# Attention scores with bf16 masks, two heads issued in turn on the two row halves, and bias products behind

## The edit

The masks and the chunk rows become bf16. In `scores` the products are issued in another order: the short tile's first half; then the long tile's key products of all heads, the two halves in turn, then their masks likewise; then the wait on `pe_pair` and the short tile's second half; then, for c, all bias products, those of the long tile first. The short tile's key products set the start flag on the first head of a bank region only. The bank of the short tile is now complete last, so `nmaxes` takes it last. In `values` two heads, which write the two halves of the output's partitions, are issued in turn for each key tile.

```diff
@@ -135,10 +135,10 @@
 
     place[0] = mix_base
     hankel = sb("hankel", [P, 8, S])
-    mask_a1 = sb("mask_a1", [P, S])
-    mask_c1 = sb("mask_c1", [P, S])
-    mask_t0 = sb("mask_t0", [P, P])
-    chunk_l = sb("chunk_l", [P, P])
+    mask_a1 = sb("mask_a1", [P, S], BF16)
+    mask_c1 = sb("mask_c1", [P, S], BF16)
+    mask_t0 = sb("mask_t0", [P, P], BF16)
+    chunk_l = sb("chunk_l", [P, P], BF16)
     flip = sb("flip", [P, P])
     invw = sb("invw", [P, 2, S])
     pool_w = sb("pool_w_sb", [P, 2, 2, P])
@@ -954,8 +954,8 @@
         def nmaxes(l, kind):
             bk = [bank[5], bank[6], bank[7]] if kind == "a" else [bank[0], bank[1], bank[3]]
             o = 20 if kind == "a" else 36
-            for b in range(3):
-                dve.wait_ge(sc_ps[kind], 3 * l + b + 1)
+            for done, b in enumerate((1, 2, 0)):
+                dve.wait_ge(sc_ps[kind], 3 * l + done + 1)
                 n = 4 if b == 0 else 2
                 at = o + (0 if b == 0 else 2 + 2 * b)
                 r = V.tensor_reduce(small[:, at:at + n], bk[b][:, :].rearrange("p (h k) -> p h k", h=n), AX.X, ALU.max,
@@ -1366,35 +1366,67 @@
             return r
 
         def scores(l, kind):
+
             bk = [bank[5], bank[6], bank[7]] if kind == "a" else [bank[0], bank[1], bank[3]]
-            for t in range(TT):
-
-                m, ranges = ((mask_t0, [(64, 128)]) if t == 0 else
-                             (mask_a1, [(0, 128), (192, 256)]) if kind == "a" else (mask_c1, [(192, 256)]))
+            masked = {0: (mask_t0, [(64, 128)]),
+                      1: (mask_a1, [(0, 128), (192, 256)]) if kind == "a" else (mask_c1, [(192, 256)])}
+
+            def head(pair, n):
+                return 2 * pair + n if kind == "a" else 2 * n + pair
+
+            def key_part(t, pair, n, first):
+                rows = slice(HD * pair, HD * pair + HD)
+                b, c, _ = score_at(kind, t, head(pair, n))
+                w = P * (t + 1)
+                q, k = (q_a[rows, n, :], k_a[rows, :]) if kind == "a" else (q_c[rows, n, :], k_c[rows, n, :])
+                return T.matmul(bk[b][:, c:c + w], q[:, t * P:t * P + P], k[:, 0:w], start=first, stop=False,
+                                skip_group_check=True)
+
+            def mask_part(t, pair, n, span):
+                rows = slice(HD * pair, HD * pair + HD)
+                b, c, _ = score_at(kind, t, head(pair, n))
+                a, z = span
+                return T.matmul(bk[b][:, c + a:c + z], chunk_l[rows, :], masked[t][0][rows, a:z], start=False,
+                                stop=(kind == "a"), skip_group_check=True)
+
+            def bias_part(t, pair, n):
+                h = head(pair, n)
+                b, c, _ = score_at(kind, t, h)
+                for kt in range(t + 1):
+                    j = P * (t - kt)
+                    r = T.matmul(bk[b][:, c + kt * P:c + kt * P + P], hankel[:, 4 * l + h, j:j + P], flip[:, :],
+                                 start=False, stop=True, skip_group_check=True)
+                return r
+
+            for n in range(2):
+                key_part(0, 0, n, n == 0)
+            for n in range(2):
+                r = mask_part(0, 0, n, masked[0][1][0])
+            r.then_inc(pe_pair, 1)
+            pairs[0] += 1
+            for n in range(2):
                 for pair in range(2):
-                    rows = slice(HD * pair, HD * pair + HD)
+                    key_part(1, pair, n, n == 0)
+            for span in masked[1][1]:
+                for n in range(2):
+                    for pair in range(2):
+                        r = mask_part(1, pair, n, span)
+                        if kind == "a" and span == masked[1][1][-1] and n == 1:
+                            r.then_inc(sc_ps[kind], 1)
+            pe.wait_ge(pe_pair, pairs[0])
+            for n in range(2):
+                key_part(0, 1, n, False)
+            for n in range(2):
+                r = mask_part(0, 1, n, masked[0][1][0])
+            if kind == "c":
+                for pair in range(2):
                     for n in range(2):
-                        h = 2 * pair + n if kind == "a" else 2 * n + pair
-                        w = P * (t + 1)
-                        b, c, _ = score_at(kind, t, h)
-                        dst = bk[b][:, c:c + w]
-                        q, k = (q_a[rows, n, :], k_a[rows, :]) if kind == "a" else (q_c[rows, n, :], k_c[rows, n, :])
-                        T.matmul(dst, q[:, t * P:t * P + P], k[:, 0:w], start=True, stop=False, skip_group_check=True)
-                        for a, z in ranges:
-                            r = T.matmul(bk[b][:, c + a:c + z], chunk_l[rows, :], m[rows, a:z], start=False,
-                                         stop=(kind == "a"), skip_group_check=True)
-                        for kt in range(t + 1 if kind == "c" else 0):
-
-                            j = P * (t - kt)
-                            r = T.matmul(bk[b][:, c + kt * P:c + kt * P + P], hankel[:, 4 * l + h, j:j + P], flip[:, :],
-                                         start=False, stop=True, skip_group_check=True)
-                    if t == 0 and pair == 0:
-
-                        r.then_inc(pe_pair, 1)
-                        pairs[0] += 1
-                        pe.wait_ge(pe_pair, pairs[0])
-                    else:
-                        r.then_inc(sc_ps[kind], 1)
+                        r = bias_part(1, pair, n)
+                    r.then_inc(sc_ps[kind], 1)
+                for pair in range(2):
+                    for n in range(2):
+                        r = bias_part(0, pair, n)
+            r.then_inc(sc_ps[kind], 1)
 
         def transposes(l, kind):
             bk = [bank[5], bank[6], bank[7]] if kind == "a" else [bank[0], bank[1], bank[3]]
@@ -1410,12 +1442,12 @@
             pe.wait_ge(pt_out[kind], 3 * l + 3)
             if kind == "c":
                 pe.wait_ge(y_lo["a"], l + 1)
-            for h in range(4):
-                rows = slice(HD * (h % 2), HD * (h % 2) + HD)
-                for t in range(TT):
-                    for kt in range(t + 1):
-                        v = v_a[:, kt, HD * (h // 2):HD * (h // 2) + HD] if kind == "a" else v_c[:, kt, HD * h:HD * h + HD]
-                        r = T.matmul(bank[2][rows, (h // 2) * S + t * P:(h // 2) * S + t * P + P], v,
+            for g in range(2):
+                for t, kt in ((0, 0), (1, 0), (1, 1)):
+                    for h in (2 * g, 2 * g + 1):
+                        rows = slice(HD * (h % 2), HD * (h % 2) + HD)
+                        v = v_a[:, kt, HD * g:HD * g + HD] if kind == "a" else v_c[:, kt, HD * h:HD * h + HD]
+                        r = T.matmul(bank[2][rows, g * S + t * P:g * S + t * P + P], v,
                                      probs_t[:, t + kt, h * P:h * P + P], start=(kt == 0), stop=(kt == t))
             r.then_inc(pv_ps[kind], 1)
```

## The computation

```python
def sliding_window_sink_attention(q, k, v, sinks):     # a: 4 query heads, 2 key heads of 64
    scores = einsum(q, k_band) * HEAD_DIM ** -0.5
    scores = where(valid, scores, NEG_INF)             # own and previous chunk of 64
    probs = softmax(concatenate([scores, sink]))[..., :-1]
    return einsum(probs, v_band)

def chunk_relbias_attention(q, k, v, rel_bias):        # c: 4 heads of 64
    scores = einsum(q, k_band) * HEAD_DIM ** -0.5 + bias   # bias by clipped distance
    probs = softmax(where(valid, scores, NEG_INF))     # all chunks up to the own one
    return einsum(probs, v_band)
```

## The kernel as it stood

| What | Value |
|---|---|
| time, median of 3 (lowest, highest) | 1516.03 us (1515.0, 1519.83) |
| the profiled execution's span | 1512.6 us |
| TensorE busy | 1485.8 us, 98% |
| VectorE busy, ScalarE busy | 1158.1 us, 77%; 918.9 us, 61% |
| share of the chain that ended last on TensorE | 93% |
| layer 0: a scores | 58.35 to 63.33 us |
| layer 0: a transposes begin | 75.90 us |
| layer 0: c scores, then a values (24 records, 1.73 us) | 77.21 to 87.09 us, to 88.82 us |
| layer 0: VectorE begins the c maxima | 83.53 us |
| layer 0: c transposes begin | 97.23 us |
| layer 1: a scores; c scores, then a values | 410.69 to 415.66 us; 429.55 to 443.49 us, to 446.73 us |

### Its profile

How to read it: one execution, slowest core, us unless ns; L and a number is a source line. 1 busy time by engine, 2 the same in 40 slices (tenths; PEclk the granted TensorE clock), 3 DMA queues, 4 the chain that set the end, 5 groups by cost and what they waited for, 6 DMA issues and landing times.

```text
span 1512.6 us, 21375 instructions
## 1 busy us (share of the span) xinstructions
PE 1485.8 (98%) x8149; PEld 1269.2 (84%) x8149; DVE 1158.1 (77%) x917; ACT 918.9 (61%) x798; POOL 49.7 (3%) x75
## 2 busy tenths in 40 slices
PE   8999999999999999999999999999999999999996
PEld 8989999998987888888878888888887887888884
DVE  5865544447447688898888888888888889888886
ACT  6655434435546477666767667667766766676773
POOL 4300000000201000000000000000000000000000
PEclk9999999999989899999999999999999999999999
DMA  9625555555537499999999989989999999998961
GB/s 288 212 87 186 176 192 190 177 191 167 167 111 279 157 372 370 350 340 371 346 345 370 372 315 373 375 318 370 367 347 343 373 362 324 373 373 315 370 242 70
DMA packets 195404, 432.18 MB, mean 286 GB/s; under 512 B 15220, under 2 KB 29608, under 8 KB 195096
## 3 DMA queue, kind: packets, MB, share of 16 engines
q1 hardware_dynamic: 193464, 424.19, 79.2%
q10 hardware_dynamic: 1296, 5.77, 1.0%
q0 software_dynamic: 592, 1.50, 0.3%
HBM read 429.32 MB, written 2.11 MB: 285 GB/s over the span
## 4 chain that ended last, share of the span: by engine, by line
PE 93%; DVE 3%; SPq 2%; DMA 1%; issue 1%; ACT 1%; DVEq 0%
PE bank L1297 28%; PE bank L1299 28%; PE bank L1298 28%; PE bank L1564 2%; PE bank L1591 2%; PE bank L1553 2%; DMA ring_a<-in_w_in 1%; PE bank L1382 1%; SPq L339 1%; DVE x L906 1%; PE bank L1389 1%; PE bank L1418 1%; PE bank L1384 0%; SPq L341 0%; DVE h_lo L877 0%
## 5 line engine op out<-in xcount | busy, mean ns | idle before, releaser
L858 DVE TENSOR_TENSOR ring_a_lo<-ring_a,w_hi 128x2048 fp32r<-128x2048 f32 x234 | 529.4, 2295 | 132.6 <-ACT w_hi L532 132.6
L1297 PE MATMUL bank<-w_hi,h_lo 128*128 128x512 f32 (+2 forms) x1472 | 576.2, 391 | 1.5 <-DVE h_lo L1229 1.5
L1299 PE MATMUL bank<-w_hi,h_hi 128*128 128x512 f32 (+2 forms) x1472 | 567.5, 386 | 0.0
L532 ACT ACTIVATE w_hi<-ring_a 128x2048 fp32r<-128x2048 f32 x234 | 435.2, 1914 | 88.8 <-PE bank L1299 57.0
L858 DVE TENSOR_TENSOR ring_b_lo<-ring_b,w_hi 128x2048 fp32r<-128x2048 f32 x168 | 376.9, 2287 | 32.1 <-ACT w_hi L532 32.1
L1297 PEld LDWEIGHTS bank<-w_hi,h_lo 128*128 128x128 f32 x1472 | 277.1, 188 | 57.0 <-issue 4.5
L1299 PEld LDWEIGHTS bank<-w_hi,h_hi 128*128 128x128 f32 x1472 | 276.8, 188 | 55.8
L532 ACT ACTIVATE w_hi<-ring_b 128x2048 fp32r<-128x2048 f32 x168 | 309.0, 1911 | 0.0
L1298 PE MATMUL bank<-ring_a_lo,h_hi 128*128 128x512 f32 (+2 forms) x800 | 304.8, 381 | 0.0
L1298 PE MATMUL bank<-ring_b_lo,h_hi 128*128 128x512 f32 x672 | 261.9, 390 | 0.0
L800 ACT ACTIVATE sm_buf<-bank 128x512 f32<-128x512 f32 x56 | 33.5, 598 | 280.6 <-PE bank L1299 280.6
(11 more groups left out here) (257 smaller groups left out, 966.5 us busy)
## 6 DMA issues: line engine op xcount, KB each, us to landing
ring_b<-in_moe_w_up SPq DMA_DIRECT2D x64, 1024.0 KB, 5.3
ring_a<-in_moe_w_down SPq DMA_DIRECT2D x64, 1024.0 KB, 5.1
ring_a<-in_moe_w_gate SPq DMA_DIRECT2D x56, 1024.0 KB, 5.3
ring_b<-in_moe_w_gate SPq DMA_DIRECT2D x56, 1024.0 KB, 5.2
ring_a<-in_moe_w_up SPq DMA_DIRECT2D x48, 1024.0 KB, 5.3
ring_b<-in_moe_w_down SPq DMA_DIRECT2D x48, 1024.0 KB, 5.0
ring_a<-in_w_in SPq DMA_DIRECT2D x14, 1024.0 KB, 7.0
ring_a<-in_ffn_w_gate SPq DMA_DIRECT2D x14, 1024.0 KB, 5.1
```

The lines of the kernel that those rows point to most:

```text
L532: nc.scalar.activation(w_hi[:, buf, :], slot_ap(slot), ACT.Copy).then_inc(hi_done, 1)
L858: V.tensor_tensor(ring_lo(slot), slot_ap(slot), w_hi[:, buf, :], ALU.subtract).then_inc(lo_done, 1)
L1297: T.matmul(dst, l_lo, r_hi, start=first, stop=False, skip_group_check=True)
L1299: return T.matmul(dst, l_hi, r_hi, start=False, stop=last, skip_group_check=True)
```

## On the chip

The edit saved 1.1% of the run time.

The changed kernel takes 1496.07 us (median of 4, 1495.4 to 1496.42); the kernel before, run beside it, 1515.51 us (median of 4, 1508.37 to 1519.83). The ratio is 0.989, 95% interval 0.9851 to 0.9928. The executions of the kernel before spread over 11 us and those of the changed one over 1 us; that spread turns out to be part of the answer.

The account below looks back on a forecast made before the run. TensorE was taken to bound the kernel from layer 0's first scores to its second transposes. Layer 0's 3.2 us and layer 1's 5.3 made 8.5, plus 1 for the clock: 1516.0 - 9.5 = 1506.5 us, range 1499 to 1513.

Parts of the forecast that it names:

- Masks in bf16 save 2.6 us a layer: a and c scores, each layer: f32 masks of about 3.6 us fall to an estimated 1.0 us in bf16.
- Two heads run side by side on the two halves and save 2.2 us in the long tiles: Long-tile key products, a and c: alternating 64-row halves overlap, so 4.5 us become 2.3.
- Value products of two heads in turn save 0.5 us a layer: Value products, 24 records at 1.73 us: alternating column halves perhaps saves 0.5 us per layer.
- The bias products stay: Bias products of the scores: taken as unchanged, with no saving counted.
- TensorE sheds 5.3 us a layer: TensorE, each layer: some 5.3 us shed through masks 2.6, key products 2.2 and value products 0.5.
- Layer 0 gives back less than it sheds, about 3.2 us: Layer 0: at most 2.2 + 0.9, about 3.2 us, until VectorE's queue holds TensorE.
- One us for the clock in layer 1: Layer 1, c scores through a values: 13.4 us at clock 0.50, 6.7 shorter at full clock; 1 us counted.
- The way to the slower side: Halves do not overlap and layer 0's clock drops to 0.50, costing about 7 us: 1518 us; chance of slower 0.12.

## Looking back

### Why the prediction was right in direction and half the size

The main cause of the outcome: in the kernel before, TensorE (whose products here use either 64 rows of the array, for keys and masks, or all 128, for the bias) went from half-array key products to full-array bias products and back for every head of the c scores. Moving only the bias products behind all others took 3.18 us from each layer's c scores (9.88 to 6.70) and also ended the stretches at half clock: 1501.7 us in place of 1520.1 on the same chip. The whole order with f32 masks gave 1497.5 us, the bf16 masks by themselves 1504.8 (the kernel before 1515.5 beside both).

The profiled executions gained 18.5 us where 9.5 was forecast. Of the some 9 us between them, 5.2 is the clock of layer 1 (counted with 1, measured 6.2), 2.6 is work in layer 1 (7.9 where 5.3 was forecast), and 1.4 is layer 0 (4.6 with its c values where 3.2 was forecast). So the forecast was small because it held the bias products unchanged and nearly wrote off the clock.

Point by point:

- **Masks in bf16 save 2.6 us a layer: right.** With that alone the a scores fell by 1.80 us and the c scores by 1.12, 2.9 in all. A 64-column mask of two f32 records at 0.17 us became one record at 0.03.
- **Two heads run side by side on the two halves and save 2.2 us in the long tiles: right in mechanism.** The four heads' key products of a long tile went from four times 0.49 (a) and 0.63 (c) to 0.97 us each, 2.5 us together. Of that, 0.56 (four times 0.63 less 0.49) is the price of the full array between them, told in the next point, and not overlap. What was credited to the in-turn issue does not need it: with the halves issued one after the other the scores took 2.42 and 5.19 us, beside 2.37 and 5.13. What it needs is that no full-array product stands between them, and more: in the kernel with only the bias products moved, masks still stand between the keys, and only the two heads where the halves meet ran side by side (four records in 0.54 us).
- **Value products of two heads in turn save 0.5 us a layer: right in size.** 24 records went from 1.73 to 1.46 us, twice a layer, 0.54. That is far from two at a time, and no run took this part alone.
- **"The bias products stay": the step that failed.** They are the same 24 records, but go from 4 x 0.42 + 4 x 0.64 = 4.2 us to 2.88 in one run, 0.12 us a record. A visit to the full array cost 0.16 us on the bias (0.64 against 4 x 0.12) and 0.14 on the key product behind it (0.63 against 0.49 where none stood before), 0.3 us per head, eight times a layer. The trace of the kernel before held this: the same key product stands there with 0.49 us in a and 0.63 in c, and the difference was not asked about. The Trainium skill (TensorEngine Tiling (Array Packing), Key Properties) says that changing the tiling mode drains TensorE. The 0.14 and 0.16 us fit that, but do not prove it: a weight load that no longer runs beside the product before it would cost time at the same places, and no run separates the two. With the bias products put back behind every two heads, five visits more cost 1.64 us, 0.33 each.
- **TensorE sheds 5.3 us a layer: it shed 7.9** (a scores 2.60, c scores 4.75, values 0.54).
- **Layer 0 gives back less than it sheds, about 3.2 us: right, but another queue holds TensorE.** It gave 4.3 us. This forecast rested on VectorE's queue, which was to hold TensorE behind the c scores. It did not: VectorE still finished the c probabilities 1 us before they were wanted. The first limit was the pooling input made on GpSimd behind VectorE's reciprocal: TensorE reached the pool blocks early and idled 1.62 us, after which the clock stood at a mean of 0.67 for 5.1 us and cost about 1.7 more. The prediction left out GpSimd's wait on the reciprocal, although before the change only 0.5 us lay between GpSimd's end (62.85) and the pool blocks (63.33). Two other kernels, in which TensorE idled 2.1 us there, had the same low stretch behind it; two in which it idled 1.0 and 1.4 us had none.
- **One us for the clock in layer 1, at "even odds at best": the second failed term, and the larger one.** In the profiled executions the stretch at 0.50 is gone and gave 6.2 us: layer 1 shortened by 13.8 us, of which 7.6 is work shed between the same two points. In the medians it is 1515.5 less 1508.0 (the kernel before in executions without a low stretch in the attention), some 7.5 us; the other 12.0 us is work. All four executions of the changed kernel had a clock of 0.991 or more, and so had all 16 of the four kernels that kept the whole new order, most of it, or only the bias part of it. The kernel before had it in 5 of 26.
- **Why the clock stays up.** With full-array products of 0.43 us added behind each c head, the c scores grew from 9.9 to 16.8 us, and none of ten executions shows the fall; the kernel took 1521.5 us, 1.4 us more than the unpadded one, although 13.8 us of work had been added. So neither the length of the scores nor the changes of shape by themselves, which that kernel keeps, lowered the clock. What fits all these runs is that small products used the array thinly there; this is inferred, and what exactly counts is not shown. With bf16 masks alone, which remove 2.9 us but leave the changes of shape, the clock was 0.990 or less in three of ten. Where within the attention the second low stretch of some executions lies stays open.
- **The way to the slower side** (no overlap of halves, a clock drop in layer 0 behind an idle TensorE that waits for VectorE) came true in part: the halves overlap; the drop is there, behind a wait for GpSimd, and cost 1.7 us where 7 was feared.

Sum with the measured sizes: layer 0 4.3, layer 1 7.6 of work and 6.2 of clock, c values twice 0.27: 18.6 us, beside 18.5 of the spans.

### What to carry to other kernels

Group TensorE products by the part of the array that they use. Price a short product by its neighbours: where equal products show two prices in one trace, that difference times the count is a gain to be had. When the timed executions of a kernel spread in steps of several us, look for stretches at half clock in sparsely used stages, and count them as a term of their own, since denser issue may win them back. When TensorE is made faster ahead of a stage that another engine feeds, follow that engine's inputs to their source before crediting the whole saving.

### What the runs showed of the hardware beyond that

- Two 64-row heads run side by side also when their products are issued half after half: eight f32 records of 256 columns took 0.97 us in both orders, where four on the full array took 0.87. The Trainium skill (TensorE: Matmul & The Clock Gate, Part 3, The mechanism) describes products on different row groups as concurrent, which agrees. It also says that products start in strict program order. By that, an estimate: with one half issued after the other, the second half's four records (0.87 us at 0.22 each) could not begin before the first half's fourth, at 0.65 us, some 1.5 us in all. The 0.97 us measured does not fit this. Which record went ahead is not shown, since the trace does not name the halves.
- Adding 13.8 us of dense products to the c scores of the kernel before, 21 of whose 26 executions had low stretches that the padded one did not show, cost 1.4 us of median time.
